# RWKV mixer: entry products tile by tile, second result tile turned between the output blocks, second half's keys squared by ScalarE

## The diff under test

Six edits in the RWKV stage:

- The weights `w1` and `a1` are loaded under a semaphore of their own, as soon as the last down-projection weights before the stage have been split, and ahead of the key projection's second half.
- `lora_in` becomes four calls of `lora_tile(t, x)`, each 128 tokens wide: tile 0 with `uT` ahead of the second tile's transposes, tile 0 with `xxT` behind them, then tile 1 with both.
- The differences `xxT` of tile 0 are made on DVE within the FFN before, ahead of its last residual; tile 1's follow where all of them were made.
- The squares of the second half's keys are made by ACT in one instruction; DVE does `kd(0)` in the meantime.
- DVE splits the first result tile ahead of `y_centred(1)`, with the means of the second tile (`y_means(1)`) between the two parts.
- The second result tile is turned between the first tile's two output blocks, instead of behind both.

```diff
@@ sync engine, rwkv
+                sp.wait_ge(last_ready, 3)
+                for i, name in enumerate(("rwkv_w1", "rwkv_a1")):
+                    sp.dma_start(wa1[:, :, i, :], a[name][0].rearrange("(k p) n -> p k n", p=P)).then_inc(wa1_in, 16)
                 load_projection(K_BLOCK, w_k, 1)
...
-                sp.wait_ge(ada_step, (36 - ADA_FRONT) * KD)
-                sp.wait_ge(d_done[1], 3 * NB)
-                for i, name in enumerate(("rwkv_w1", "rwkv_a1")):
-                    sp.dma_start(wa1[:, :, i, :], a[name][0].rearrange("(k p) n -> p k n", p=P)).then_inc(lora1_in, 16)
@@ PE, rwkv
+                def lora_tile(t, x):
+
+                    ts = slice(t * P, (t + 1) * P)
+                    for k in range(KD):
+                        mm = nc.tensor.matmul(TB[0][:, ts], (wa1, wa1_mu)[x][:, k].rearrange("p i n -> p (i n)"),
+                                              (uT, xxT)[x][:, k, ts], start=x == 0 and k == 0, stop=x == 1 and k == KD - 1,
+                                              skip_group_check=True)
+                    return mm
+
+                pe.wait_ge(wa1_in, 2 * 16)
+                pe.wait_ge(uT_ready, 2)
+                lora_tile(0, 0)
                 turn_tile(q, 1)
-
-                pe.wait_ge(lora1_in, 3 * 16)
+                pe.wait_ge(shifted, 4)
+                lora_tile(0, 1)
                 pe.wait_ge(uT_ready, 4)
...
-                lora_in()
+                lora_tile(1, 0)
+                pe.wait_ge(shifted, 5)
+                lora_tile(1, 1).then_inc(lora_ready, 2)
                 pe.wait_ge(lora2_in, 2 * 16)
...
-                mixer_out(q, RWKV_OUT0, 1, m_split, lambda: turn_y(1, bank[1:3]))
+                mixer_out(q, RWKV_OUT0, 1, m_split, between_blocks=lambda: turn_y(1, bank[1:3]))
@@ ACT, rwkv
                 round_mix(MIX_V, range(1, 2))
+                act.wait_ge(kk_made, 4)
+                act.wait_ge(kk_squared, 1)
+                nc.scalar.activation(kk_sq[:], kk_toks[1][:], ACT.Square).then_inc(kk_squared, 1)
                 kk_roots(1)
@@ DVE, rwkv
-                nc.vector.tensor_scalar(xxT[:, :, 0:1], uT[:, :, 0:1], -1.0, None, ALU.mult).then_inc(shifted, 1)
-                nc.vector.tensor_tensor(xxT[:, :, 1:SEQ], uT[:, :, 0:SEQ - 1], uT[:, :, 1:SEQ], ALU.subtract).then_inc(shifted, 1)
-                dve.wait_ge(shifted, 4)
+                nc.vector.tensor_tensor(xxT[:, :, P:SEQ], uT[:, :, P - 1:SEQ - 1], uT[:, :, P:SEQ], ALU.subtract).then_inc(shifted, 1)
+                dve.wait_ge(shifted, 5)
...
                 kk_scaled(1)
-                dve.wait_ge(kk_made, 4)
+                kd(0)
                 kk_squares(1)
-                kd(0)
...
                 heads_done(3)
+                y_means(0)
                 y_centred(0)
                 y_var(0)
                 dve.wait_ge(late_step, 8)
                 for d in range(2):
                     y_scaled(0, d)
+                rest_of_y(0, G[0])
+                y_means(1)
+                rest_of_y(1, G[1])
                 y_centred(1)
-                for i in range(2):
-                    rest_of_y(i, G[i])
                 y_var(1)
@@ DVE, ffn, ahead of residual(q, 1, gate, last)
+                elif f == 2:
+                    dve.wait_ge(uT_ready, 2)
+                    nc.vector.tensor_scalar(xxT[:, :, 0:1], uT[:, :, 0:1], -1.0, None, ALU.mult).then_inc(shifted, 1)
+                    nc.vector.tensor_tensor(xxT[:, :, 1:P], uT[:, :, 0:P - 1], uT[:, :, 1:P], ALU.subtract).then_inc(shifted, 1)
```

More of the change, by code:

```diff
@@ L304, in trunk @@
         lora1_in = sem("lora1_in")
+        wa1_in = sem("wa1_in")
         lora2_in = sem("lora2_in")
@@ L1074, in rwkv @@
                 plain = ident[:, CH:CH + P]
[L1076 to L1085, removed]
                 def lora_out(e):
@@ L1215, in rwkv @@
                 pe.wait_ge(proj_out, 2)
+                pe.wait_ge(lora1_in, 16)
                 for i, (c0, c1) in enumerate(((0, P), (P, GL))):
@@ L1269, in rwkv @@
                     some(pairs_stream, 6)
-                pe.wait_ge(lora1_in, 5 * 16)
+                pe.wait_ge(lora1_in, 3 * 16)
                 for c in range(NB_L):
@@ L1818, in kk_roots @@
                 def kk_roots(d):
-                    act.wait_ge(kk_squared, d + 1)
+                    act.wait_ge(kk_squared, 2 * d + 1)
                     r = rstat[:, 32 + 16 * d:48 + 16 * d]
@@ L2264, in rwkv @@
                 normed(q, 1, 3)
-                dve.wait_ge(lora1_in, 3 * 16)
+                dve.wait_ge(wa1_in, 2 * 16)
                 for i in range(2):
@@ L2302, in kk_squares @@
                 def kk_squares(d):
-                    chain(nc.vector.tensor_tensor(kk_sq[:], kk_toks[d][:], kk_toks[d][:], ALU.mult))
+                    if d == 0:
+                        chain(nc.vector.tensor_tensor(kk_sq[:], kk_toks[d][:], kk_toks[d][:], ALU.mult))
+                    else:
+                        dve.wait_ge(kk_squared, 2)
                     nc.vector.tensor_reduce(rstat[:, 32 + 16 * d:48 + 16 * d],
@@ L2508, in rest_quarter, with mean_of, y_means @@
                         ins.then_inc(split[i], 1)
-                def y_centred(t):
+                y_banks_of = (G, [bank[1], bank[0]])
+                def mean_of(t):
+                    return rstat_of(96, t).rearrange("p (j e) -> p j e", e=2)
+                def y_means(t):
                     dve.wait_ge(ys_ready, t + 1)
-                    mean = rstat_of(96, t).rearrange("p (j e) -> p j e", e=2)
-                    y_banks = (G, [bank[1], bank[0]])[t]
+                    mean, y_banks = mean_of(t), y_banks_of[t]
                     for e in range(2):
@@ L2518, in y_centred @@
                     chain(nc.vector.tensor_scalar(rstat_of(96, t), rstat_of(96, t), 1.0 / HD, None, ALU.mult))
+                def y_centred(t):
+                    mean, y_banks = mean_of(t), y_banks_of[t]
                     for e in range(2):
```

## The program it belongs to

```python
def rwkv7_mixer(x, mu, w_rkv, w0, w1, w2, a0, a1, a2, g1, g2, k_k, k_a, r_k, ln_w, ln_b, w_out):
    xx = jnp.pad(x, ((0, 0), (1, 0), (0, 0)))[:, :-1] - x
    xrkv = x[None] + xx[None] * mu[:3, None, None, :]
    r, k, v = jnp.einsum('nbsd,nde->nbse', xrkv, w_rkv)
    xw = x + xx * mu[3]
    xa = x + xx * mu[4]
    ...
    w_log = -jax.nn.softplus(-(w0 + jnp.tanh(xw @ w1) @ w2)) - 0.5
    a = jax.nn.sigmoid(a0 + (xa @ a1) @ a2)
    g = jax.nn.sigmoid(xg @ g1) @ g2
    kk = (k * k_k).astype(f32).reshape(B, S, H, N)
    kk = kk / jnp.maximum(jnp.sqrt(jnp.sum(kk * kk, axis=-1, keepdims=True)), 1e-12)
    ...  # the state is updated token by token and read as y
    mean = jnp.mean(y, axis=-1, keepdims=True)
    var = jnp.mean(jnp.square(y - mean), axis=-1, keepdims=True)
    yn = ((y - mean) * lax.rsqrt(var + GN_EPS)).reshape(B, S, D) * ln_w.astype(f32) + ln_b.astype(f32)
    bonus = (jnp.sum(rh * kh * r_k.astype(f32), axis=-1, keepdims=True) * vh).reshape(B, S, D)
    out = ((yn + bonus).astype(x.dtype)) * g
    return out @ w_out
```

## Baseline

| what | value |
|---|---|
| time, median of 3 runs | 1207.41 us (1202.86 to 1208.27) |
| profiled execution, its own time | 1205.72 us |
| its span in the profile | 1204.0 us |
| PE busy | 1120.2 us (93%) |
| DVE busy | 895.6 us (74%) |
| ACT busy | 549.4 us (46%) |
| chain that ended last | PE 73%, DVE 18%, ACT 4%, issue 3% |

### One profiled run, no edit

How to read it: one execution, slowest core, us unless ns; L and a number is a source line. 1 busy time by engine, 2 the same in 40 slices (tenths; PEclk the granted TensorE clock), 3 DMA queues, 4 the chain that set the end, 5 groups by cost and what they waited for, 6 DMA issues and landing times.

```text
span 1204.0 us, 18255 instructions
## 1 busy us (share of the span) xinstructions
PE 1120.2 (93%) x6994; PEld 892.1 (74%) x6994; DVE 895.6 (74%) x1226; ACT 549.4 (46%) x739; POOL 33.3 (3%) x40
## 2 busy tenths in 40 slices
PE   5899999989789999999999999798999978999998
PEld 2678888777467788887778888576676857888886
DVE  4788888779978888887888887899783377554453
ACT  3345434555755445436455344564532325444331
POOL 2000000000000000000000000000004200000000
PEclk8999999989899999999999999899998889999999
DMA  9879898376227888895878987422631213745550
GB/s 339 289 280 312 287 330 301 109 268 151 70 70 261 303 305 287 310 319 171 284 260 300 333 294 274 127 88 68 179 121 34 79 58 122 244 169 165 207 175 35
DMA packets 186677, 252.24 MB, mean 210 GB/s; under 512 B 30513, under 2 KB 122673, under 8 KB 186609
## 3 DMA queue, kind: packets, MB, share of 16 engines
q1 hardware_dynamic: 182386, 250.79, 61.8%
q10 hardware_dynamic: 4224, 0.52, 0.3%
HBM read 249.19 MB, written 2.10 MB: 209 GB/s over the span
## 4 chain that ended last, share of the span: by engine, by line
PE 73%; DVE 18%; ACT 4%; issue 3%; DMA 1%; SPq 0%; POOL 0%; DVEq 0%; ACTq 0%; POOLq 0%
PE bank L793 21%; PE bank L795 20%; PE bank L794 20%; DVE ada_acc L2101 3%; DVE gu_lo L2173 3%; ACT gu_hi L1567 2%; PE bank L859 1%; DVE dn_lo L2183 1%; DVE gu_lo L2257 1%; DMA front<-in_ada_w_dram 1%; DVE probs L2723 1%; PE bank L1083 1%; PE bank L802 1%; PE bank L768 1%; PE bank L1165 1%
## 5 line engine op out<-in xcount | busy, mean ns | idle before, releaser
L793 PE MATMUL bank<-gu_hi,xT_hi 128*128 128x512 f32 (+1 forms) x944 | 377.3, 400 | 17.8 <-DVE xT_lo L2222 6.1
L795 PE MATMUL bank<-gu_hi,xT_lo 128*128 128x512 f32 (+1 forms) x944 | 371.4, 393 | 0.0
L794 PE MATMUL bank<-gu_lo,xT_hi 128*128 128x512 f32 (+1 forms) x944 | 370.2, 392 | 0.0
L2173 DVE TENSOR_TENSOR gu_lo<-raw,gu_hi 128x2048 fp32r<-128x2048 f32 (+1 forms) x106 | 235.1, 2250 | 20.9 <-ACT gu_hi L1567 20.7
L793 PEld LDWEIGHTS bank<-gu_hi,xT_hi 128*128 128x128 f32 x944 | 180.1, 191 | 62.0 <-DVE xT_lo L2222 7.0
L795 PEld LDWEIGHTS bank<-gu_hi,xT_lo 128*128 128x128 f32 x944 | 180.2, 191 | 38.8
L794 PEld LDWEIGHTS bank<-gu_lo,xT_hi 128*128 128x128 f32 x944 | 180.5, 191 | 36.9 <-issue 0.7
L1567 ACT CAST gu_hi<-raw 128x2048 fp32r<-128x2048 f32 (+1 forms) x108 | 199.9, 1883 | 14.3 <-DMA raw<-in_ffn_w_gu_dram 10.5
L2101 DVE SCALAR_TENSOR_TENSOR ada_acc<-ada_raw,cact,ada_acc 128x512 f32<-128x512 f32 x224 | 168.3, 751 | 10.2
L1585 ACT ACTIVATE hid<-bank 128x256 f32<-128x256 f32 x88 | 33.6, 381 | 220.1 <-PE bank L795 220.1
L793 PE MATMUL bank<-dn_hi,hT_hi 128*128 128x512 f32 x320 | 131.3, 410 | 1.8 <-DVE dn_lo L2183 1.8
(11 more groups left out here) (293 smaller groups left out, 1123.2 us busy)
## 6 DMA issues: line engine op xcount, KB each, us to landing
raw<-in_ffn_w_gu_dram SPq DMA_DIRECT2D x176, 512.0 KB, 8.5
ada_raw<-in_ada_w_dram SPq DMA_DIRECT2D x128, 512.0 KB, 7.0
raw<-in_ffn_w_down_dram SPq DMA_DIRECT2D x40, 1024.0 KB, 5.0
raw<-in_rwkv_w_rkv_dram SPq DMA_DIRECT2D x24, 512.0 KB, 4.7
raw<-in_dsa_w_in_dram SPq DMA_DIRECT2D x16, 512.0 KB, 5.0
front<-in_ada_w_dram SPq DMA_DIRECT2D x12, 512.0 KB, 9.7
last_raw<-in_ffn_w_down_dram SPq DMA_DIRECT2D x4, 1024.0 KB, 8.8
raw<-in_dsa_w_out_dram SPq DMA_DIRECT2D x8, 512.0 KB, 4.8
```

Source lines behind the costliest of these rows:

```text
L793: nc.tensor.matmul(out_ap, sta_hi, mov_hi, start=start, stop=False, skip_group_check=True)
L794: nc.tensor.matmul(out_ap, sta_hi, mov_lo, start=False, stop=False, skip_group_check=True)
L795: return nc.tensor.matmul(out_ap, sta_lo, mov_hi, start=False, stop=stop, skip_group_check=True)
L2173: nc.vector.tensor_tensor(gu_lo[:, par, ks, 0:width], buf[:, i, 0:4 * width].rearrange("p (k c) -> p k c", k=4), gu_hi[:, par, ks, 0:width ...
```

## On the chip

Change in run time: -0.57%.

| what | before | changed |
|---|---|---|
| time, median of 9 runs | 1207.85 us | 1200.29 us |
| lowest and highest | 1201.59 to 1208.86 us | 1195.40 to 1201.51 us |
| profiled execution, its own time | 1205.72 us | 1197.75 us |
| its span in the profile | 1204.0 us | 1196.0 us |

The ratio is 0.9943, with a 95% interval of 0.9930 to 0.9957. On 1207.85 us that is 6.9 us less, between 5.2 and 8.5; the two medians lie 7.6 us apart.

The account below looks back on a forecast made before the run. The prediction saw a chain across engines bounding the RWKV stage at entry, second-half keys and exit. Terms: 2 + 1.1 + 5 = 8 us, less 1 for later waits; 1207.4 - 7.4 = 1200.0 us, range 1194.5 to 1205.5.

Parts of the forecast that it names:

- the exit: RWKV stage's end: turning the second tile between the output blocks and splitting the first earlier, counted as 5 us gained.
- idle time: At the exit: split and residual run under the second block, so some 3.4 us of TensorE idle time go.
- The slow products: At the exit: products at 0.43 us instead of 0.23 after TensorE's idle time; about 2.4 us of them go.
- The wait between the blocks: At the exit: second tile finished about 1.4 us later, so TensorE waits about 1 us between the output blocks.
- Earlier splitting of the first tile gives 0.6.: At the exit: splitting the first result tile earlier was claimed to gain 0.6 us.
- The entry: RWKV stage's start: a quarter of the first low-rank products runs ahead of the second tile's transposes; 2 of 9.1 us gained.
- The keys: Second half's keys: VectorE's square of 1.23 us goes to ScalarE, beside a scaling already queued; 1.1 us gained.
- The 1 us taken off for later waits: Deduction from the summed gains: later waits were expected to take back 1 us.
- The strongest way to slower: Exit wait stretches, slowing 24 second-block products by 0.2 us each; entry gains nothing; 1209 us; slower given 0.06.

## Looking back

### Why the prediction was right in its total, and where a step was off

The total was forecast as 1200.0 us, 7.4 less, and measured as 1200.29, with a ratio of 0.9943 (0.9930 to 0.9957), which is 6.9 us less. The main cause is the place where the second result tile is turned. With only that put back behind both output blocks the time returned to that of the kernel before (ratio 1.0000, 0.9985 to 1.0015). Made alone in the kernel before, the same edit brought 0.9972 (0.9956 to 0.9987), 3.4 us.

**How the turning works.** Before, four things stood in a row at the exit: turning the second tile on PE, splitting it, emptying the first bank on DVE, and the next block. PE stood idle for 2.98 us, ran six products of that block and then eight at 0.43 us a start instead of 0.23. With the turning between the blocks, DVE does its part under the second block. The stretch from the first tile's last `y_tok` instruction to the thirteenth product of the next FFN went from 39.64 to 34.73 us, and to 33.93 where the turning was the only edit of the exit. The prediction counted 5 us here (its parts, 3.4 + 2.4 - 1 + 0.6, add up to 5.4), and 4.91 was measured, but the parts differ. From the turning to the next block it took 4.02 us, all of which went: 1.04 for the turning itself and 2.98 of idle time, where the prediction had 3.4 of idle time and nothing for the turning. Its 3.4 fits the time from 990.60 to 994.01 us, but the turning ends only at 991.03. The slow products gave 1.7 us (7.17 for the 24 products before, 5.45 after), where the prediction had 2.4, which is twelve slow products and not eight. Filler products in the idle time, with the wait left as it was, took the slow products away and shortened the stretch by 1.6 us: that is the clock's part at this block.

**The wait between the blocks** was forecast as about 1 us, for the second tile, which was to be done 1.4 us later; it was done 0.8 us later. The wait came, with 1.13 us in front of the second turning and another 0.53 behind it, but it cost nothing of its own. What starts the second block is the last quarter of its weights, which DVE splits last: the block starts 0.10 us behind that split in all seven kernels other than the one before, and 0.17 behind it there. In the order of the kernel before, with the filler products added, TensorE waited there for 0.70 us. In the new order, with the turning put back, it waited 2.56 us; the second block then fell to the lower clock as well, and the stretch grew to 41.82 us, 2.2 longer than in the kernel before. So the 1.0000 measured for the turning put back holds more than the turning's own gain.

**The step that failed: "Earlier splitting of the first tile gives 0.6."** It brought the first output product 1.2 us nearer, and in the traces cost more than it brought. With only this order put back, the stretch was 0.8 us shorter (33.93 against 34.73). Splitting the tile used to fill DVE's wait for ACT's squares. Now DVE waits 0.70 us there, and everything behind it, the second block's last weights included, comes 0.8 us later. The first block's start was the wrong mark to count by, as the second block waits for DVE and not for the first. The 0.8 us is from the traces; the ratio with the order put back, 0.9956 (0.9939 to 0.9972), lies on the other side of 0.9943 and is too wide to tell. So the exit's 4.9 us are 4.0 and 1.7 for the turning, less 0.8 for the order.

**The entry** was counted with 2 us and gave 2.8: from the second tile's last residual to the hidden values it took 12.59 us instead of 15.40. With the entry put back alone the ratio rose from 0.9943 to 0.9967, which is 2.9 us. The reason given for keeping it low was half right. ACT's rounding does set the hidden values now, 0.9 us behind the last product, but DVE's shorter difference instruction (1.23 us against 2.27) brings the first mix and the rounding forward too. The prediction read the first eight instructions as 0.35 us each; the row has 16 records in 5.66 us, two for each instruction, so an instruction took 0.71. The 9.1 us are not touched by this.

**The keys** were counted with 1.1 us and gave 1.36 by themselves: 4.96 us instead of 6.32 from scaling to norm, and 6.33 again with the square back on DVE. That it reaches the end is not shown: the ratio with the keys put back, 0.9955 (0.9943 to 0.9968), fits and does not prove it, and from the scaling to the last copy of `U` it took 132.9 to 134.2 us in the four kernels with the new keys and 132.5 to 134.1 in the four with the old ones.

**The sum.** The terms as written, 2 + 1.1 + 5, less 1, give 7.1 us, and the forecast used 7.4. In the two profiles the terms are 2.81 + 1.36 + 4.91 = 9.1 us. The changed kernel started the stage 0.4 us later and lost another 0.7 us in the middle, from the keys' norm to the last copy of `U`, which makes the 8.0 us between the spans. The times give 6.9 us (5.2 to 8.5), and 9.1 lies above that.

The 1 us taken off for later waits was a guess, and something of its kind may be there. The change does not touch the instructions of the middle, yet it took 126.1 to 127.2 us in the three kernels with the old entry and the old keys and 127.7 to 129.3 in the five others. Its mean granted clock was 0.93 in those three and in the changed kernel, and 0.92 in the other four. Taken over the three profiles with both the old entry and the old keys, and the three with both new, entry, keys and middle together went from 148.8 to 146.1 us, 2.7 less; with the exit's 4.9 that is 7.6, which lies inside the interval. One profile of each kernel is too few to say whether the change lengthens the middle or the executions merely differ. That the total met the measured one is in part luck: the entry and the keys were counted low, the split had the wrong sign, and the deduction had no wait to go by. With the turning alone the times show 3.4 us where the stretch shows 5.7; that is left open. From the thirteenth product of the next FFN to the end it is 192.6 us in the profiles of the kernel before and of the changed one, so what the stage gains is passed on.

The strongest way to slower had the new wait dropping the clock for the second block. The wait came, 1.66 us in two pieces with transposes between them, and the second block's products stayed at 0.23. It also had the shorter entry products paying for their weights twice; they cost 0.28 us more, 3.90 against 3.62.

### What to carry to other kernels

Where two engines hand a tile back and forth between two large runs of TensorE, put the small TensorE step between the runs: the other engine's part then lies under the second run, and the clock stays up behind it. Before an early start is counted as a gain, look for what the run behind it waits for, as here the second block waited for the last item on VectorE's list, and a step pulled forward there had filled a wait. Measure edits that work together both ways, each alone and each undone: the turning moved its stretch by 5.7 us alone and by 7.1 when undone, and the time by 3.4 and by 6.9.

### What the runs showed of the hardware

- The lower clock can set in after TensorE is at work again. In the kernel before it stood idle for 2.98 us, ran six products from 994.01 us at 0.23 to 0.3 us a start, and then eight at 0.43, which is half the rate, 1.2 GHz against 2.4. The Trainium skill, TensorE: Matmul & The Clock Gate, "Part 1: The HAM clock gate", says that the throttled state is the default and that activity releases it. The filler products agree, in one profile: with the idle time filled and nothing else changed, none of the 24 products was slow. With the turning put back in the changed kernel, idle times of 2.56 and 2.98 us were followed by eight and seven slow products; behind the waits of 1.13 and 0.53 us in the changed kernel none was slow.
- Which stretches fall to the lower clock is not fixed by the instructions that lead up to them. At 835 to 860 us the mean granted clock was 0.93 in five of eight profiles and 1.00 in three, though the kernel before and the one with fillers, which are the same up to there, are one of each; one such fall costs an estimated 1.6 us (eight products at 0.2 more), as much as one of the terms that were to be measured.
- Products in float32 with 128 columns take 0.12 us a record (1.95 us for 16), those with 256 columns 0.23 (3.62 for 16). Two runs of 128 columns, 3.90 us, cost only 0.28 us more than one of 256.
